# A hybrid decoder step on eight cores: MLP norm transposed by DMA, four moves in the middle stage

## The chip, the cores and the metric

The kernel runs on all 8 cores of one Trainium2 chip. Each core has TensorE (PE, matmuls), VectorE (DVE), ScalarE (ACT), GpSimd (POOL) and SyncE (SP, which here only issues transfers), and 16 DMA engines that all queues share. PE writes its results to eight PSUM banks; everything else lies in SBUF. The time is that of the slowest core, in microseconds of the device; the number given for a kernel is the median of several runs.

## The reference

One layer of a decoder that has attention heads and a convolution side by side, cut to what matters here:

```python
xn = rms_norm(h, norm_mix);  q, k, v, a, b = split(xn @ w_in)
attn = sliding_window_attention(rope(q), rope(k), v, sinks)      # window 128, 16 heads, 4 kv heads
u    = a * sigmoid(b)                                            # gated conv input
conv = silu(layer_norm(depthwise_conv31(u) + b_dw))
h    = h + concat(attn, conv) @ w_out
h    = h + relu(rms_norm(h, norm_mlp) @ w_up) ** 2 @ w_down
y    = rms_norm(h, norm_final)                                   # also returned: new k/v caches, conv states
```

The model width is 2048, the MLP's 8192. There are 4 prompts of 2048 tokens (with 16 learned tokens ahead) and 128 sequences of 8 new tokens.

## The kernel before

Each core has half a prompt (8 blocks of 128 tokens), 16 short sequences (block 9) and a halo block 0 of earlier tokens, and all weights; no core waits for another. Each engine has its own program, written out by hand in order; semaphores join them, and each `wait_ge` names one. A wait holds up everything behind it on its engine. Stages, in order:

1. *q/k/v projections.* 28 items (`qitems`). PE multiplies (L456), ACT copies, DVE rotates, PE transposes (L483) out of banks 2 and 3, ACT copies the transposed block to `QT` or `KT` (L899). Items take banks 0 and 1 in turn.
2. *Middle stage.* A list (`MID`) interleaves three things. For each of 8 channel tiles `c` and three token groups: a gate matmul (`pe_gate`, L499) and a value matmul (`pe_value`, L511), over banks 0 to 2 in turn; ACT takes the gate's tanh, DVE multiplies. The conv of the tile before (`pe_conv`, L537): three groups of 32 small matmuls against diagonal tiles, all in bank 3, which DVE empties into `yT` (`dve_y`, L1237). And steps of the attention (scores, softmax on DVE and ACT, values, small transposes such as L606). The conv reads `MT`, four shifted copies of the gated tile `UT`, which SP makes with 16 transfers per channel tile (`sp_shift`, L1663).
3. *Output projection.* 72 groups of 8 matmuls (`pe_out`, L670), first the attention half of `w_out` for all blocks, then the conv half; DVE adds each bank to the residual `h` (`dve_out`, L1385), which SP loads in quarters of 512 columns, the first one in two parts (`sp_h`, L1667). PE takes a bank again only when DVE has added the group four before. The conv of the last channel tile and the LayerNorm's six sums (`pe_ln`, L644) stand between these groups. POOL loads the weights, converting to bf16, into two buffers in turn (`pool_load_w`).
4. *MLP norm.* In the last 18 groups, a block's two last groups follow each other. ACT squares, DVE sums, ACT takes the root, DVE scales the block into one of three row buffers (`dve_norm`, L1109), PE transposes it in 16 pieces (`pe_norm_tr`, L439), DVE and ACT copy these to `xT2` (L1144, L868).
5. *MLP.* A first up projection (12 groups of 16 matmuls, `pe_up`, L684, four for each three blocks), then a long stretch of up and down products (L696, L712, L777), and the final norm.

The first up groups wait until DVE has made all 72 adds, since they take the same banks. While they run, DVE forms sums of `xT2` (`dve_S`) for the products that follow.

Of the kernel before, what the change touches and what calls it, by code (L numbers as in the profile page):

```python
# [11 lines left out]
D = 2048  # L12
# [8 lines left out]
def build_nc():  # L21
# [36 lines left out]
    with es:  # L58
# [40 lines left out]
        xnb_b = xnb + [alloc("xnb2b", [128, D], BF16)]  # L99
        sqscr = [alloc("sqscr%d" % i, [128, 512], BF16) for i in range(2)]  # L100
# [183 lines left out]
        d_y = sem("d_y")  # L284

# [108 lines left out]

        def Hview(ut):
            return ut[:, 1056:1664].rearrange("p (s j) -> p s j", j=38)
# [10 lines left out]
        LN_PE = {7 + 2 * j: (j // 2, j % 2) for j in range(6)}  # L407
        LN_DVE = {11: [("v", 0, 0)], 14: [("v", 1, 0)], 18: [("v", 2, 0)]}
        for j in range(12):
            LN_DVE.setdefault(11 + 2 * j, []).append(("c" if j < 6 else "s", (j % 6) // 2, j % 2))  # L410
# [75 lines left out]
        def pe_gate(e, c, tg):  # L486
# [16 lines left out]
        def pe_value(e, c, tg):  # L503
# [11 lines left out]
        def pe_conv(e, c, g):  # L515

            bank, dg = PB[(4, 5, 4)[g] if c == 7 else 3], diag[c % 2]
            e.wait_ge(s_diag, c + 1)
            e.wait_ge(d_m, 256 * (c + 1))
            if c < 7:  # L520
# [194 lines left out]
        def pe_pair(e, s_, ft, j):  # L715
# [5 lines left out]
            else:  # L721
                e.wait_ge(s_ur, 12)
                e.wait_ge(s_evd, evd_after(18))
                e.wait_ge(s_eva, eva_after(18))
# [56 lines left out]
        def pe_program(e):  # L781
# [5 lines left out]
            for i in range(nq + 3):  # L787
                if i == 2:
# [15 lines left out]
            for what, c, tg in MID:  # L804
                if what == "g":
# [11 lines left out]
            for i in range(72):  # L817
                if i > 0:
                    pe_out(e, i)
                if i == 5:  # L820
# [4 lines left out]
                dg, b = OUT[i]  # L825
                if i >= 54 and dg == 3 and b >= 3:
                    pe_norm_tr(e, 10 + b - 3, xnb_b[(b - 2) % 3])
            for q in range(12):
                pe_up(e, q)
                if q in (1, 2):  # L830
                    pe_norm_tr(e, 16 + q, xnb_b[(7 + q) % 3])
# [185 lines left out]
        def act_program(e):  # L1017
# [46 lines left out]
            for i in range(36, 72):  # L1064
                dg, b = OUT[i]
                if dg == 2 and b >= 4:
                    act_norm_ev(e, 10 + b - 4, xT2, b - 4)
# [4 lines left out]
            act_norm_ev(e, 16, xT2, 6)  # L1072
            for n in range(12):
# [4 lines left out]
                if n in (1, 2):  # L1078
                    act_norm_ev(e, 16 + n, xT2, 6 + n)
# [148 lines left out]
        def dve_y(e, c, g):  # L1228
            bank, n = PB[(4, 5, 4)[g] if c == 7 else 3], 512 if g < 2 else 128
# [161 lines left out]
        def dve_S(e, which, half_):  # L1391

            r = slice(4 * half_, 4 * half_ + 4)
            if which == 0:
                if half_ == 0:
                    e.wait_ge(s_evd, evd_after(17))
                    e.wait_ge(s_eva, eva_after(17))
# [12 lines left out]
        def dve_T(e, which, s_, ft, j):  # L1410
# [9 lines left out]
            else:  # L1420
                e.wait_ge(s_tr, 76)
# [57 lines left out]
        def dve_program(e):  # L1479
# [35 lines left out]
            for i in range(72):  # L1515
                if i == 4:
                    dve_y(e, 7, 0)
                elif i == 5:
# [3 lines left out]
                if i >= 54 and dg == 3 and b >= 4:  # L1522
                    dve_norm_ev(e, 10 + b - 4, xT2, b - 4)
# [17 lines left out]
            e.wait_ge(s_tr, 4 * 16)  # L1541
            dve_norm(e, 18, hb(9), xnb_b[9 % 3][:].rearrange("p (d n) -> p d n", d=4), 20 + 18, g4())
            dve_norm_ev(e, 16, xT2, 6)
            for n in range(12):
# [6 lines left out]
                if n in (1, 2):  # L1551
                    dve_norm_ev(e, 16 + n, xT2, 6 + n)
# [72 lines left out]
        def pool_program(e):  # L1625
# [26 lines left out]
            for t in range(7, len(wtiles)):  # L1652
                pool_load_w(e, t)
# [16 lines left out]
        def sp_program(e):  # L1670
# [26 lines left out]
            sp_h(e, 0, 1, 5, d_h[0])  # L1697
            sp_shift(e, 7, (0, 1))
            sp_h(e, 0, 5, 10, d_h[4])
# [173 lines left out]
```

## Time and profile before

| | |
|---|---|
| time, median of 3 runs | 1484.56 us (1482.52 to 1487.12) |
| profiled execution | 1482.5 us; span of its slowest core 1481.0 us |
| spans of the 8 cores | 1472.8 to 1481.0 us, granted clock 0.990 to 0.994 |
| busy: PE, DVE, ACT, POOL | 1431.1, 781.2, 336.6, 81.5 us |
| DMA | mean 101 GB/s; 295 GB/s in the slice of 370 to 407 us |
| weight load of 2048 KB, issue to landing, median | `w_out` 16.8 us, `w_up` 15.4 us |
| stages, by PE's timeline | q/k/v to 144 us, middle stage to 369, output projection to 523, first up projection to 558, MLP to the end |

All times are microseconds from the start of the span. The profile follows one execution on its slowest core. "Idle before" in a row of the timeline is time in which that engine stood, with what released it. Consecutive like instructions are merged into one row, xN; a line number is that of the kernel before. PE's matmuls are pipelined, so the modelled end of a row lies a little behind the start of the next.

### The profile page before, as it was taken

What the parts mean: (1) busy time and instruction counts of PE and PEld (TensorE: products, weight loads), DVE (VectorE), ACT (ScalarE), POOL (GpSimd) and SP (SyncE); (2) the same over time, 40 slices, a digit from 0 to 9 for tenths busy, and PEclk for the clock granted to TensorE, in tenths of its full rate; (3) what the DMA queues carried; (4) which work ended last, traced back from release to release, by engine and by line L of the source; (5) the groups of instructions that cost most, each with busy time, mean ns of one, the idle gap of its engine ahead of it and who ended that gap; (6) DMA issues with size and microseconds to landing.
All of it is one profiled execution on the core that took longest, in us unless ns stands there. A gap on an engine that the chain in (4) does not pass through costs nothing.

```text
span 1481.0 us, 24482 instructions; the slowest of 8 cores (1472.8 to 1481.0 us)
## 1 busy us (share of the span) xinstructions
PE 1431.1 (97%) x8280; PEld 691.0 (47%) x8280; DVE 781.2 (53%) x1442; ACT 336.6 (23%) x730; POOL 81.5 (6%) x85
## 2 busy tenths in 40 slices
PE   5999999999899999999999999999999999999997
PEld 3544545555344454444444444444444444444443
DVE  4722677777285765445445445445435435534556
ACT  4722322322354531011002002002101101100245
POOL 0010000000000000000000000000000000000042
PEclk9999999999999999999999999999999999999999
DMA  9985572835953336564354346334533543345346
GB/s 281 202 129 71 95 109 59 147 73 105 295 152 58 58 58 126 84 126 97 65 90 74 58 62 110 58 57 76 95 58 57 91 80 58 57 82 89 58 101 240
DMA packets 95912, 149.59 MB, mean 101 GB/s; under 512 B 4273, under 2 KB 59313, under 8 KB 93393
## 3 DMA queue, kind: packets, MB, share of 16 engines
q0 software_dynamic: 76048, 91.85, 39.4%
q1 hardware_dynamic: 19090, 54.80, 12.1%
q8 instruction: 73, 1.20, 0.3%
q10 hardware_dynamic: 656, 1.38, 0.3%
q14 instruction: 45, 0.37, 0.1%
HBM read 215.61 MB, written 15.99 MB: 156 GB/s over the span
## 4 chain that ended last, share of the span: by engine, by line
PE 90%; DMA 3%; DVE 3%; issue 2%; ACT 1%; SPq 1%; DVEq 0%; ACTq 0%
PE pb L777 25%; PE pb L712 19%; PE sc L777 8%; PE pb L670 8%; PE pb L456 6%; PE sc L712 5%; PE pb L499 4%; PE pb L511 4%; PE pb L696 3%; PE pb L684 2%; DMA xs<-xin 1%; DMA h<-xin 1%; PE pb L537 1%; SPq L1663 1%; PE sc L439 1%
## 5 line engine op out<-in xcount | busy, mean ns | idle before, releaser
L777 PE MATMUL pb<-W,AM 128*128 128x512 bf16 x1728 | 384.7, 379 | 0.0
L777 PEld LDWEIGHTS pb<-W,AM 128*128 128x128 bf16 x1728 | 169.1, 98 | 203.9
L1477 DVE TENSOR_TENSOR h<-h,pb 128x512 f32<-128x512 f32 x216 | 148.5, 687 | 201.2 <-PE pb L777 201.1
L777 PE MATMUL sc<-W,AM 128*128 128x512 bf16 x576 | 136.1, 379 | 0.0
L969 ACT ACTIVATE r<-pb 128x512 f32<-128x512 f32 x15 | 9.0, 597 | 478.0 <-PE pb L696 478.0
L712 PE MATMUL pb<-xT,TB 128*128 128x512 bf16 x480 | 113.4, 379 | 0.0
L456 PE MATMUL pb<-W,xT 128*128 128x512 bf16 x416 | 94.0, 379 | 1.3 <-ACT xT L868 1.0
L777 PEld LDWEIGHTS sc<-W,AM 128*128 128x128 bf16 x576 | 56.4, 98 | 68.0
L1477 DVE TENSOR_TENSOR h<-h,sc 128x512 f32<-128x512 f32 x72 | 49.5, 688 | 67.5 <-PE sc L777 67.5
L712 PE MATMUL pb<-xT,W 128*128 128x512 bf16 x360 | 85.0, 379 | 0.0
L712 PE MATMUL pb<-SA,TB 128*128 128x512 bf16 x360 | 85.0, 379 | 0.0
L1385 DVE TENSOR_TENSOR h<-h,pb 128x512 f32<-128x512 f32 x72 | 49.0, 685 | 51.1 <-PE pb L670 40.2
L712 PEld LDWEIGHTS pb<-xT,TB 128*128 128x128 bf16 x480 | 47.0, 98 | 56.6
L499 PE MATMUL pb<-xT,W 128*128 128x384 bf16 (+1 forms) x384 | 71.9, 343 | 0.9 <-ACT QT L899 0.9
L670 PE MATMUL pb<-W,QT 128*128 128x512 bf16 x288 | 66.1, 389 | 5.5 <-DVE h L1385 5.4
L924 ACT ACTIVATE Pb<-sc,negm 128x128 bf16<-128x128 f32 (+1 forms) x144 | 42.9, 380 | 114.6 <-DVE negm L1279 108.8
L511 PE MATMUL pb<-xT,W 128*128 128x384 bf16 (+1 forms) x384 | 68.2, 331 | 0.0
L670 PE MATMUL pb<-W,ATc 128*128 128x512 bf16 x288 | 63.3, 379 | 0.2
L1425 DVE TENSOR_TENSOR TB<-W 128x1024 bf16<-128x1024 bf16 x60 | 41.2, 687 | 39.2 <-PE pb L712 29.3
L996 ACT ACTIVATE R<-pb 128x512 f32<-128x512 f32 x30 | 17.9, 597 | 189.0 <-PE pb L712 189.0
L456 PEld LDWEIGHTS pb<-W,xT 128*128 128x128 bf16 x416 | 39.5, 98 | 44.6 <-issue 1.9
L857 ACT ACTIVATE sqscr<-h 128x512 bf16<-128x512 f32 x72 | 45.3, 630 | 49.6 <-DVE h L1477 28.1
(190 smaller groups left out, 1628.3 us busy)
## 6 DMA issues: line engine op xcount, KB each, us to landing
W<-w_up POOLq DMA_DIRECT2D x16, 2048.0 KB, 15.4
W<-w_down POOLq DMA_DIRECT2D x16, 2048.0 KB, 14.7
MT<-UT SPq DMA_DIRECT2D x120, 104.0 KB, 2.4
xs<-xin SPq DMA_DIRECT2D x10, 1024.0 KB, 11.6
W<-w_in POOLq DMA_DIRECT2D x8, 1024.0 KB, 15.6
W<-w_out POOLq DMA_DIRECT2D x4, 2048.0 KB, 16.8
y<-h SPq DMA_DIRECT2D x8, 1024.0 KB, 4.7
h<-xin SPq DMA_DIRECT2D x3, 2304.0 KB, 13.9
```

What stands on the lines that cost most here:

```text
L456: ins = e.matmul(PB[k][:], xT[:, kc, b * 128:(b + 1) * 128], Wt[:, kc, :], start=(kc == 0), stop=(kc == 15))
L499: ins = e.matmul(PB[(2 * i) % 3][:, 0:t1_ - t0], Wt[:, kc, o:o + 128], xT[:, kc, t0:t1_], start=(kc == 0), stop=(kc == 15))
L511: ins = e.matmul(PB[(2 * i + 1) % 3][:, 0:t1_ - t0], Wt[:, kc, o:o + 128], xT[:, kc, t0:t1_], start=(kc == 0), stop=(kc == 15))
L670: ins = e.matmul(PB[OB[i]][:], lhs, Wt[:, c, (dg % 2) * 512:(dg % 2) * 512 + 512], start=(c == 0), stop=(c == 7))
L696: ins = e.matmul(PB[6][:], xT2[:, kc, 1024:1152], W[(T_MLP + ft) % 2][:, kc, :], start=(kc == 0), stop=(kc == 15))
L712: ins = e.matmul(PB[bank][:], wt[:, kc, :], act[:, kc, :], start=(first and kc == 0), stop=(kc == 7), skip_group_check=True)
L777: ins = e.matmul(PB[DB[i % 4]][:], AM[:, c, (b - 1) * 128:b * 128], Wt[:, c, (dg % 2) * 512:(dg % 2) * 512 + 512], start=(c == 0), stop=(c ...
L857: e.activation(out=scr, in_=h[:, dg, blk - 1, :], func=AF.Square, scale=float(1.0 / np.sqrt(D)), accum_out=sqp[:, 9 * (n // 36) + blk - 1, ...
L924: ins = e.activation(out=Pb[k][:, i, 0:nk], in_=S4[:, i, 0:nk], func=AF.Exp, scale=0.125, bias=negm[k][:, i:i + 1])
L1385: e.tensor_tensor(out=hv, in0=hv, in1=PB[OB[i]][:], op=ALU.add).then_inc(s_oh, 1)
L1425: e.tensor_tensor(out=TB[which][:], in0=in0[:, :, :], in1=in1[:, :, :], op=ALU.subtract).then_inc(s_T[which], 1)
L1477: e.tensor_tensor(out=hv, in0=hv, in1=PB[DB[i % 4]][:], op=ALU.add).then_inc(s_dh, 1)
```

## The change

Five edits:

- *First gate group.* `pe_gate(0, 0)` moves from the middle stage into the last round of the q/k/v loop, ahead of the transposes of the last item, and waits only for bank 0 to be emptied; the waits for the last item go to the value matmul behind it.
- *Conv bank.* The third conv group of a channel tile goes to bank 1 (channel tiles 0 to 5) or 2 (channel tile 6) instead of 3, so it waits for the tanh that empties bank 1, not for DVE. A later value matmul that takes that bank waits for DVE's `dve_y`.
- *Residual.* SP issues the second part of the first quarter directly behind the first, ahead of its 8 copies for the last conv (ACT issues the other 8); POOL holds the second `w_out` tile until that part has landed.
- *Last conv.* It stands behind seven output groups instead of six, the LayerNorm's work two groups later.
- *MLP norm.* The transposes on PE and the copies on DVE and ACT go. SP issues for each block one transposing transfer from its row buffer to `xT2`. There are five row buffers, two of them in the place of `QT`; four of the nine blocks wait for an earlier transfer before they take its buffer again. The up projection, the sums and the first products wait for the transfers.

```diff
+        xnq = [alloc("xnq%d" % i, [128, D], BF16, at=offs["QT"] + i * D * 2) for i in range(2)]
+        xn9 = [xnb_b[1], xnb_b[2], xnq[0], xnq[1], xnb_b[0], xnb_b[1], xnb_b[2], xnq[0], xnb_b[0]]
+        FREE9 = {5: 0, 6: 1, 7: 2, 8: 4}
...
+        def conv_bank(c, g):
+            if c == 7:
+                return PB[(4, 5, 4)[g]]
+            return PB[3] if g < 2 else PB[1] if c < 6 else PB[2]
...
-        LN_PE = {7 + 2 * j: (j // 2, j % 2) for j in range(6)}
+        LN_PE = {9 + 2 * j: (j // 2, j % 2) for j in range(6)}
...
@@ def pe_gate
+            elif i == 0:
+                e.wait_ge(s_qc, qc_after[-2])
+                e.wait_ge(s_rm, 2 * (nq - 1))
@@ def pe_value
+            if i % 3 == 0 and i >= 6:
+                e.wait_ge(s_y, i - 3)
...
+            if i == 0:
+                e.wait_ge(s_qc, qc_after[-1])
+                e.wait_ge(s_rm, 2 * nq)
@@ def pe_conv
-            if c < 7:
+            if c < 6 and g == 2:
+                e.wait_ge(s_sig, 3 * c + 6)
+            elif c == 6 and g == 2:
+                e.wait_ge(s_u, 24)
+            elif c < 7:
@@ def pe_up
-            e.wait_ge(s_evd, evd_after(9 + 3 * (tg + 1)))
-            e.wait_ge(s_eva, eva_after(9 + 3 * (tg + 1)))
+            for i in range(3 * tg, 3 * tg + 3):
+                e.wait_ge(d_tr[i], 16)
@@ def pe_program
+                if i == nq + 2:
+                    pe_gate(e, 0, 0)
...
-                if i == 5:
+                if i == 6:
                     for g in range(3):
                         pe_conv(e, 7, g)
...
-                if i >= 54 and dg == 3 and b >= 3:
-                    pe_norm_tr(e, 10 + b - 3, xnb_b[(b - 2) % 3])
@@ def dve_program
-                if i >= 54 and dg == 3 and b >= 4:
-                    dve_norm_ev(e, 10 + b - 4, xT2, b - 4)
...
-                        elif b >= 5:
-                            e.wait_ge(s_tr, 4 * (10 + b - 4))
-                        dve_norm(e, 10 + b - 2, hb(b - 1), xnb_b[(b - 1) % 3][:].rearrange(
+                        elif b - 2 in FREE9:
+                            e.wait_ge(d_tr[FREE9[b - 2]], 16)
+                        dve_norm(e, 10 + b - 2, hb(b - 1), xn9[b - 2][:].rearrange(
@@ def pool_program
+                if t == 8:
+                    e.wait_ge(d_h[4], 16)
                 pool_load_w(e, t)
@@ def sp_program
             sp_h(e, 0, 1, 5, d_h[0])
+            sp_h(e, 0, 5, 10, d_h[4])
             sp_shift(e, 7, (0, 1))
-            sp_h(e, 0, 5, 10, d_h[4])
...
+            for i in range(9):
+                e.wait_ge(s_xn, 11 + i)
+                e.dma_start_transpose(out=xT2[:, :, i * 128:(i + 1) * 128],
+                                      in_=xn9[i][:]).then_inc(d_tr[i], 16)
```

PE's order at the end of the q/k/v projections (`qb` is the rotated item, `W_60` and `W_59` the two weight buffers), before and then now; line numbers are each kernel's own:

```order
L456 MATMUL pb<-W_59,xT 128x512 x16
L483 MATMUL pb<-ident,qb_103 128x128 x4
L456 MATMUL pb<-W_59,xT 128x512 x16
L483 MATMUL pb<-ident,qb_104 128x128 x4
L483 MATMUL pb<-ident,qb_105 128x128 x4
L483 MATMUL pb<-ident,qb_103 128x128 x4
L499 MATMUL pb<-xT,W_60 128x384 x16
```

The same place now:

```order
L465 MATMUL pb<-W_59,xT 128x512 x16
L492 MATMUL pb<-ident,qb_105 128x128 x4
L465 MATMUL pb<-W_59,xT 128x512 x16
L492 MATMUL pb<-ident,qb_106 128x128 x4
L492 MATMUL pb<-ident,qb_107 128x128 x4
L511 MATMUL pb<-xT,W_60 128x384 x16
L492 MATMUL pb<-ident,qb_105 128x128 x4
```

The gate group, the 128x384 row, stands ahead of the last item's four transposes instead of behind them.

SP's order at the last shifted copies and the residual, before and now:

```order
L1663 DMA MT<-UT_110 32x1664 x16
L1667 DMA h<-xin 128x4x512
L1663 DMA MT<-UT_111 32x1664 x8
L1667 DMA h<-xin 128x5x512
L1667 DMA h<-xin 128x9x512
L1703 DMA ncs<-uo 8x1024 x16
```

The same place now:

```order
L1673 DMA MT<-UT_112 32x1664 x16
L1677 DMA h<-xin 128x4x512
L1677 DMA h<-xin 128x5x512
L1673 DMA MT<-UT_113 32x1664 x8
L1677 DMA h<-xin 128x9x512
L1713 DMA ncs<-uo 8x1024 x16
```

The second part of the first quarter (128x5x512) stands ahead of the 8 copies for the last conv.

PE's order from the conv half of the output projection into the norm and the up projection; before, up to the second block's transposes, and now, through the whole up projection (the 128x384 row) to the first MLP products:

```order
L670 MATMUL pb<-W_60,ATc 128x512 x144
L670 MATMUL pb<-W_59,ATc 128x512 x48
L439 MATMUL sc<-ident,xnb_63 128x128 x8
L439 MATMUL pb<-ident,xnb_63 128x128 x8
L670 MATMUL pb<-W_59,ATc 128x512 x16
L439 MATMUL sc<-ident,xnb2b 128x128 x8
L439 MATMUL pb<-ident,xnb2b 128x128 x8
L670 MATMUL pb<-W_59,ATc 128x512 x16
```

The same place now:

```order
L691 MATMUL pb<-W_60,ATc 128x512 x144
L691 MATMUL pb<-W_59,ATc 128x512 x144
L705 MATMUL pb<-xT_97,W_60 128x384 x192
L717 MATMUL pb<-W_59,xT_97 128x512 x16
L733 MATMUL pb<-xT_97,W_59 128x512 x8
L733 MATMUL pb<-SA_130,TB_133 128x512 x8
```

The transposes (`ident`, L439) between the output groups are gone; 144 matmuls follow each other on each weight buffer.

## Rows read from the trace of the kernel before

**Rows 1.** chain that ended last, by engine (the page's part 4)
```profile
PE 90%; DMA 3%; DVE 3%; issue 2%; ACT 1%; SPq 1%; DVEq 0%; ACTq 0%
```

**Rows 2.** waits of PE: us in total, times, longest us
```profile
PE pb L537 <- DVE yT L1237: 8.8, 7, 2.5
```

**Rows 3.** timeline, end of q/k/v: start, us, instruction [idle before, releaser]
```profile
142.51 0.38 PE L483 MATMUL pb<-ident,qb 128*128 128x128 bf16 x4 [1.61 <-DVE qb L1175]
143.84 4.44 PE L499 MATMUL pb<-xT,W 128*128 128x384 bf16 x16 [0.95 <-ACT QT L899]
148.21 0.23 PE L562 MATMUL sc<-KT,QT 64*128 64x128 bf16 x1
152.12 2.76 PE L499 MATMUL pb<-xT,W 128*128 128x384 bf16 x16
...
143.10 0.60 ACT L899 ACTIVATE QT<-pb 128x512 bf16<-128x512 bf16 x1 [0.92 <-PE pb L483]
```

**Rows 4.** middle stage: three rows of PE's timeline, two of the chain
```profile
201.60 4.95 PE L499 MATMUL pb<-xT,W 128*128 128x384 bf16 x16
...
284.19 0.67 PE L537 MATMUL pb<-MT,diag 128*32 128x128 bf16 x32 [1.13 <-DVE yT L1237]
...
286.00 0.27 PE L606 MATMUL pb<-ident,Ob 128*128 128x128 bf16 x2 [0.48 <-DVE QT L1324]
...
280.39 0.22 DVE UT L1219
...
285.57 0.29 DVE QT L1324
```

**Rows 5.** timeline, output projection; last row: stretch's busy, PEclk, DMA, GB/s
```profile
363.44 0.88 POOL L1600 DMA_DIRECT2D W<-w_out  x1 [36.11 <-PE pb L511]
...
364.02 0.44 SPq L1667 DMA_DIRECT2D h<-xin  x1
...
381.38 2.48 DVE L1385 TENSOR_TENSOR h<-h,pb 128x512 f32<-128x512 f32 x4 [9.48 <-DMA h<-xin]
...
382.21 5.93 PE L670 MATMUL pb<-W,QT 128*128 128x512 bf16 x16 [5.44 <-DVE h L1385]
...
388.07 4.12 PE L537 MATMUL sc<-MT,diag 128*32 128x512 bf16 x96
...
392.13 3.63 PE L670 MATMUL pb<-W,QT 128*128 128x512 bf16 x16
...
396.42 1.46 PE L644 MATMUL pb<-yb,ones 128*128 128x384 bf16 x8 [0.66 <-ACT yb L941]
...
380.00:384.00 4.00, 1.79 (x5) 0.71 (x6) 2.48 (x4) 0.00 (x0) 0.00 (x0) 0.51 1.11 275
```

**Rows 6.** timeline, MLP norm and up projection: DVE's rows, then PE's
```profile
494.63 0.68 DVE L1385 TENSOR_TENSOR h<-h,pb 128x512 f32<-128x512 f32 x1
...
503.98 0.69 DVE L1385 TENSOR_TENSOR h<-h,pb 128x512 f32<-128x512 f32 x1 [0.70 <-PE pb L670]
...
504.85 2.35 DVE L1109 SCALAR_TENSOR_TENSOR xnb<-h,stat,gbc 128x2048 bf16<-128x2048 f32 x1
...
507.78 0.42 DVE L1144 COPY xT<-sc 128x512 bf16<-128x512 bf16 x1
...
452.56 41.60 PE L670 MATMUL pb<-W,ATc 128*128 128x512 bf16 x192
...
523.51 5.36 PE L684 MATMUL pb<-xT,W 128*128 128x384 bf16 x32
...
534.22 23.56 PE L684 MATMUL pb<-xT,W 128*128 128x384 bf16 x144
```

**Rows 7.** transfers: SP's copies in the timeline; then x, KB, us to landing
```profile
199.00 10.67 SPq L1663 DMA_DIRECT2D MT<-UT  x16
...
y<-h SPq DMA_DIRECT2D x8, 1024.0 KB, 4.7
...
h<-xin SPq DMA_DIRECT2D x1, 1024.0 KB, 17.2
```

More of the change, by code:

```diff
@@ L284, in build_nc @@
         d_y = sem("d_y")
+        d_tr = [sem("d_tr%d" % i) for i in range(9)]
         wtiles = [("qkv", i) for i in (2, 0, 1)] + [("ab", i) for i in range(4)] + [("oa", 0), ("oa", 1), ("oc", 0), ("oc", 1)]
@@ L406, in build_nc @@
         OB = [(6, 2, 3, 7)[i % 4] if i < 36 else i % 4 for i in range(72)]
-        LN_PE = {7 + 2 * j: (j // 2, j % 2) for j in range(6)}
-        LN_DVE = {11: [("v", 0, 0)], 14: [("v", 1, 0)], 18: [("v", 2, 0)]}
+        LN_PE = {9 + 2 * j: (j // 2, j % 2) for j in range(6)}
+        LN_DVE = {13: [("v", 0, 0)], 16: [("v", 1, 0)], 20: [("v", 2, 0)]}
         for j in range(12):
-            LN_DVE.setdefault(11 + 2 * j, []).append(("c" if j < 6 else "s", (j % 6) // 2, j % 2))
+            LN_DVE.setdefault(13 + 2 * j, []).append(("c" if j < 6 else "s", (j % 6) // 2, j % 2))
         def dve_groups(n):
@@ L515, in pe_conv @@
         def pe_conv(e, c, g):
-            bank, dg = PB[(4, 5, 4)[g] if c == 7 else 3], diag[c % 2]
+            bank, dg = conv_bank(c, g), diag[c % 2]
             e.wait_ge(s_diag, c + 1)
             e.wait_ge(d_m, 256 * (c + 1))
-            if c < 7:
+            if c < 6 and g == 2:
[3 more added lines that the diff above has]
+            elif c < 7:
                 if 3 * c + g > 0:
@@ L804, in pe_program @@
             for what, c, tg in MID:
-                if what == "g":
+                if (what, c, tg) == ("g", 0, 0):
+                    continue
+                elif what == "g":
                     pe_gate(e, c, tg)
@@ L1065, in act_program @@
                 dg, b = OUT[i]
-                if dg == 2 and b >= 4:
-                    act_norm_ev(e, 10 + b - 4, xT2, b - 4)
                 e.wait_ge(s_oh, i + 1)
@@ L1071, in act_program @@
                     act_sqrt(e, 10 + b - 1, 20 + 2 * b)
-            act_norm_ev(e, 16, xT2, 6)
             for n in range(12):
@@ L1228, in dve_y @@
         def dve_y(e, c, g):
-            bank, n = PB[(4, 5, 4)[g] if c == 7 else 3], 512 if g < 2 else 128
+            bank, n = conv_bank(c, g), 512 if g < 2 else 128
             e.wait_ge(s_cm, 3 * c + g + 1)
@@ L1395, in dve_S @@
                 if half_ == 0:
-                    e.wait_ge(s_evd, evd_after(17))
-                    e.wait_ge(s_eva, eva_after(17))
+                    for i in range(8):
+                        e.wait_ge(d_tr[i], 16)
                 ins = e.tensor_tensor(out=SA[0][:, r, :], in0=A21[:, r, :], in1=A22[:, r, :], op=ALU.add)
@@ L1420, in dve_T @@
             else:
-                e.wait_ge(s_tr, 76)
+                for i in range(9):
+                    e.wait_ge(d_tr[i], 16)
             if which == 3:
@@ L1515, in dve_program @@
             for i in range(72):
-                if i == 4:
+                if i == 5:
                     dve_y(e, 7, 0)
-                elif i == 5:
                     dve_y(e, 7, 1)
@@ L1550, in dve_program @@
                                 op=ALU.mult).then_inc(s_ua, 1)
-                if n in (1, 2):
-                    dve_norm_ev(e, 16 + n, xT2, 6 + n)
                 if 4 <= n < 10:
@@ L1714, in sp_program @@
             e.dma_start(out=gbc[:], in_=gains_d[1].partition_broadcast(128)).then_inc(d_gbc, 16)
+            for i in range(9):
+                e.wait_ge(s_xn, 11 + i)
+                e.dma_start_transpose(out=xT2[:, :, i * 128:(i + 1) * 128],
+                                      in_=xn9[i][:]).then_inc(d_tr[i], 16)
             wwait(e, T_MLP + 2)
```

12 lines of the change are left out of this document (2 added, 10 removed).

## Prediction

> **What bounds the kernel now.** I read the chain of waits first: 90% of it is PE, so only time in which PE stands, or work that PE does, can be won [rows 1]. Next I read PE's own waits, to find where it stands, then the timeline of each place that the diff touches, to find what comes last there, and the transfers last. There are four places. At the end of the q/k/v projections PE stands twice, 1.61 us and 0.95 us, and its first gate group then takes 4.44 us where the next one takes 2.76 [rows 3]. In the middle stage PE waits for DVE before the conv's third group, 8.8 us in 7 waits [rows 2]. Behind the fourth group of the output projection it stands 5.44 us for the residual, whose first quarter lands 17 us after its issue; the two groups that follow take 5.93 us where two take 3.63 [rows 5]. Where the MLP norm begins, PE transposes rows between its groups, but DVE is busy nearly as long [rows 6]. Everything behind 558 us is untouched.
>
> That a stop costs more than itself is in the rows: after the 5.44 us the granted clock is 0.51 of full speed, the lower of PE's two levels (1.2 of 2.4 GHz), and two groups lose 5.93 - 3.63 = 2.3 us [rows 5]; in the middle stage, 16 matmuls after a stop take 4.95 us against 2.76, a loss of 2.2 us [rows 3, 4].
>
> **The change part by part.**
>
> *First gate group.* It needs neither the last q block's copy nor its transposes, so it can start when the transposes ahead of it end: 142.51 - 1.61 = 140.90. At full clock it ends 2.76 us later, at 143.66. The last four transposes (0.38) follow, then the ACT copy that the scores need, which starts 0.21 us after them, takes 0.60, and is picked up by PE 0.14 us later, as in the trace: 144.99. The scores started at 148.21, so this gives 3.2 us [rows 3]. The bounds are 0 (the 2.56 us of stops stay and the clock falls all the same) and the whole gate group, 148.21 - 143.84 = 4.4.
>
> *Conv bank.* The third conv group of a channel tile no longer waits for DVE to empty bank 3. The 8.8 us are not the gain. After the conv's third group PE does a few small products and waits again, for DVE, at 286.00: that wait ends with DVE's copy at 285.57, and the chain runs back through DVE without a break to the gated product at 280.39, which only the value matmul holds up [rows 4]. DVE's order does not change, so PE stands 1.13 us longer there instead. I take 0; the bounds are 0 and 8.8 us. The new waits (the gate's tanh ahead of the conv, DVE's emptying ahead of a value group two channel tiles on) lie on work that ended microseconds before.
>
> *First quarter of the residual and the conv behind seven groups.* Before, the 1024 KB for blocks 1 to 4 are issued at 364.02, half a microsecond behind a 2048 KB weight load that POOL issues at 363.44, and land by 381.38. Now POOL holds that weight load until the whole first quarter (1024 + 1280 KB) has landed, and SP issues the second part at once, in the time in which it waited for the conv, ahead of its 8 copies. PE needs the first add when its fourth group ends, at 382.21 - 5.44 = 376.77. At the 275 GB/s that the queues moved just then, 1.05 MB need 3.8 us and a start-up of some 2 us: landed by about 370. So the stop goes, and the lower clock with it: 5.44 + 2.3. The LayerNorm's first sum, now two groups further on, no longer waits 0.66 us for ACT. Sum 8.4 us [rows 5]. What is late next is the conv: three more groups, at 41.60 / 24 = 1.73 us each [rows 6], end at 376.77 + 5.19 = 381.96, and by then its 16 copies (1664 KB) must be there, 8 of them now behind 1280 KB more. 2304 + 1664 KB are 4.06 MB, at 275 GB/s 14.8 us; from about 366 this gives 380.8. It fits by one microsecond. Bounds: 0 to 8.4. The held weight load comes some 10 us later, at 374 for 364; it is wanted at the nineteenth group, which starts near 411 on this count, and the page has 17 us from issue to landing for such a load. The residual's later quarters stay behind the copies on SP's queue; DVE needs the second at the tenth group, PE three groups on, after 396.
>
> *Norm by DMA.* PE loses nine sets of 16 transposes, ACT and DVE lose their copies out of PSUM. The end of the output projection is then set by DVE: per block two adds, a reciprocal, the norm of 2.35 us and a small sum. From an add at 503.98 to the end of these at 507.78 are 3.80 us, against two PE groups of 3.46. Six blocks follow the add at 494.63: 494.63 + 22.8 + 0.69 = 518.12; PE starts the up projection 0.14 us later, at 518.26 instead of 523.51: 5.25 us [rows 6]. Its twelve groups at 23.56 / 9 = 2.62 us are 31.4 us; they took 534.22 + 23.56 - 523.51 = 34.27: 2.85 us. Against this, PE is done with its last output group at about 515 and stands over 3 us for DVE, so I charge one stop's clock loss, 2.2 us. Sum 5.9 us. The cover for all nine transfers (512 KB each, on SP's queue, one after another) is this stretch. Block b is normed at 494.63 + 3.8(b - 2) + 0.87 + 2.35, the first at 494.1, the last near 524. The up projection wants the last three at its ninth group, 518.26 + 2.2 + 8 x 2.62 = 541.4. With T us each, queued, nine are through at 494.1 + 9T, so T up to 5.2 us costs nothing and each further microsecond 9. The trace has no crossbar transfer. Nearest is a copy within SBUF on the same queue: 16 copies of 104 KB in 10.67 us, 3.3 us for 512 KB; the ends are 2.4 (output rows, 1024 KB in 4.7) and 8.6 (the 1024 KB of the residual in 17.2) [rows 7]. I take 3.3. SP has nothing else to do until 575 us, and the reused row buffers give a transfer over 10 us before DVE wants its buffer back.
>
> The Trainium skill (DMA: Bandwidth & Descriptors, "Latency and other measured facts") has 261 GB/s for a transposing DMA with a non-contiguous middle dimension; as an estimate from that page, 2.0 us for 512 KB, hidden as well. Another page of the Trainium skill (VectorE: DVE Perf Modes, "The three transpose paths") has 1309 ns for one 128x128 through the crossbar; sixteen in a row would be an estimated 20.9 us for a block, nine blocks would end near 682, and the time would be about 1608 us. No run here shows either yet; the copies of rows 7 lie close to the first.
>
> *Sum.* 3.2 + 0 + 8.4 + 5.9 = 17.5 us. The profiled execution took 1482.5 us and is the fastest of the three shown, whose median is 1484.56; 1482.5 - 17.5 = 1465.0, and with the 2.1 us of the median 1467.
>
> **The rivals.**
> - *The copies of the last channel tile come late.* For it: one microsecond of slack, and 1280 KB more ahead of half of them. Against it: the weight load is out of their way. If they land no earlier than before, by 388.07 at the latest, PE stands 6 us and loses the clock again: the 8.4 us are gone, 1476.
> - *The conv bank is worth its waits.* For it: 8.8 us is PE's longest row in its list of waits. Against it: the unbroken chain on DVE behind it. 17.5 + 8.8: 1458.
> - *The transposing transfers are too slow (slower than before).* Place: the ninth up group. At 8.6 us each nine end at 494.1 + 77.4 = 571.5, 30.1 us late: 1467 + 30 = 1497. It decides from T = 5.2 + 17.5/9 = 7.1 us. For it: nothing in the trace is such a transfer, and a weight load runs beside the last three. Against it: the plain copies take less than half of that, and the 17.2 us are those of a transfer that shared the queues with a weight load from its first microsecond.
> - *They are half hidden*, T between 5.2 and 7.1: between 1467 and 1484, no change at the upper end.
>
> **How the numbers follow.** Forecast 0.54, with its own range 1462 to 1472 (the gate 0 to 4.4, the clock loss 0 or 2.2). Late copies 0.13, conv bank 0.06, half hidden 0.13, too slow 0.14. A measurement of this kernel can tell about 0.3%, 4.5 us, from no change. Half of "half hidden" and the first three cases are clearly faster: 0.54 + 0.13 + 0.06 + 0.06 = 0.79; the rest of it is the same, 0.07; slower 0.14. The range takes in the late copies and leaves out the slow transfers and most of the conv bank's case: 1459 to 1478.
>
> **What would show it.** Right: the first gate group at 2.8 us directly behind the second-last transposes; PE's waits for DVE before the conv gone but a longer one before the small transposes behind it; no wait at the fifth output group and two groups in 3.6 us; the first up group about 3 us behind the last output group, at half clock; no wait for a transfer in the up projection. Wrong: PE waiting for the copies at the last conv, a wait for a transfer at the fifth or ninth up group, or DVE waiting for a row buffer; and a middle stage that is shorter by several microseconds between its first and last value group.

## The result and the profile after

The changed kernel takes 1469.81 us in the median of 4 runs (1468.98 to 1472.01), the one before 1484.14 (4 runs, 1482.52 to 1487.12): a ratio of 0.9906, 95% interval 0.989 to 0.9921. It is faster by 14.3 us, where 17.5 were forecast; the time lies in the range. The profiled execution took 1468.98 us, its slowest core 1467.4. In the experiments below, executions in which a die's cores show a lower granted clock and the time is longer are left out of every median and of the ratio, which has its 95% interval in brackets.

Where the time went is best seen by stages. The table is made from PE's timeline on each core, as the distance between the starts of the first matmul of two stages; each number is the median over the eight cores, in brackets the shortest and the longest core.

| stage | before | after | difference | forecast |
|---|---|---|---|---|
| start to the first scores | 147.3 | 144.1 | 3.2 | 3.2 |
| middle stage | 220.3 | 220.3 | 0.0 | 0 |
| attention half of the output projection | 82.2 [80.1, 84.0] | 76.3 [74.6, 79.0] | 5.9 | 8.4 |
| conv half, to the first up group | 70.9 [70.9, 71.0] | 65.6 [65.6, 65.6] | 5.3 | 5.25 |
| first up projection | 34.1 [34.1, 34.3] | 33.4 [32.7, 36.4] | 0.7 | 0.65 |
| MLP to the end | 923.4 | 923.3 | 0.0 | 0 |

One row misses in its size, the attention half. The last but one agrees in the median and hides two errors of opposite sign; its spread over the cores, 3.7 us for 0.2, shows it. All rows of the trace below are of the slowest core, number 1, where no other is named.

The end of the q/k/v projections, in the timeline (start, us, instruction, idle before and releaser):

```profile
140.18 0.61 PE L492 MATMUL pb<-ident,qb 128*128 128x128 bf16 x8
140.63 2.76 PE L511 MATMUL pb<-xT,W 128*128 128x384 bf16 x16
...
144.67 0.21 PE L583 MATMUL sc<-KT,QT 64*128 64x128 bf16 x1 [1.05 <-ACT QT L917]
```

Against [rows 3]: the gate group starts where the transposes end, without a stop, and takes 2.76 us for 4.44. The scores start at 144.67 instead of 148.21.

PE's waits (us in total, times, longest):

```profile
PE sc L576 <- ACT Pb L942: 6.1, 6, 2.2
PE pb L627 <- DVE QT L1337: 4.0, 6, 0.8
```

The longest row of before, 8.8 us of the conv on DVE [rows 2], is gone. In its place PE waits six times for ACT's softmax and six times for the small transposes' input, about as long in all (10.1 us, where the conv's and the transposes' waits had 8.8 and 2.6). One of these places in the timeline, between two gate groups:

```profile
194.94 0.47 PE L576 MATMUL sc<-KT,QT 64*128 64x256 bf16 x4 [2.15 <-ACT Pb L942]
...
197.41 0.37 PE L627 MATMUL pb<-ident,Ob 128*128 128x128 bf16 x2 [1.45 <-DVE QT L1349]
...
198.05 4.68 PE L511 MATMUL pb<-xT,W 128*128 128x384 bf16 x16
```

The gate group behind the two stops takes 4.68 us, where one at full clock takes 2.76: the price of a stop that [rows 4] show at 201.60 (4.95) is paid here as well.

The output projection:

```profile
359.73 0.98 SPq L1677 DMA_DIRECT2D h<-xin  x2
...
361.81 5.52 SPq L1673 DMA_DIRECT2D MT<-UT  x8
...
367.13 10.52 PE L691 MATMUL pb<-W,QT 128*128 128x512 bf16 x48
...
376.58 0.69 DVE L1398 TENSOR_TENSOR h<-h,pb 128x512 f32<-128x512 f32 x1 [3.32 <-DMA h<-xin]
...
377.02 0.88 POOL L1608 DMA_DIRECT2D W<-w_out  x1 [55.37 <-DMA h<-xin]
...
380.07 4.14 PE L558 MATMUL sc<-MT,diag 128*32 128x512 bf16 x96 [2.42 <-DMA MT<-UT]
```

The 5.44 us stop at the fifth group [rows 5] is gone: 48 matmuls run through in 10.52 us, at full clock. A new stop of 2.42 us stands before the last conv, for its copies. The conv behind it takes 4.14 us, as it took 4.12 before, so this stop costs no clock. The windows of two stretches (us, busy time by engine, granted clock, DMA share, GB/s) show what the queues moved meanwhile:

```profile
360.00:364.00 4.00, 3.23 (x67) 2.44 (x60) 2.54 (x8) 0.00 (x0) 0.00 (x0) 1.00 0.36 104
364.00:368.00 4.00, 3.78 (x31) 1.94 (x29) 2.84 (x8) 0.35 (x1) 0.00 (x0) 1.00 0.91 275
```

The 275 GB/s of the prediction are there, but only 4 us behind the issue.

The norm and the first up projection; the rows of SPq are the transposing transfers, each row the time for which SP's queue is held:

```profile
483.58 8.04 SPq L1727 DMA_TRANSPOSE xT<-xnb  x1
...
496.05 4.69 SPq L1727 DMA_TRANSPOSE xT<-xnq  x2
...
502.44 1.27 DVE L1398 TENSOR_TENSOR h<-h,pb 128x512 f32<-128x512 f32 x2
...
504.89 1.14 POOL L1614 DMA_DIRECT2D W<-w_up  x1 [29.94 <-PE pb L691]
...
506.23 1.27 DVE L1398 TENSOR_TENSOR h<-h,pb 128x512 f32<-128x512 f32 x2
...
507.00 12.65 SPq L1727 DMA_TRANSPOSE xT<-xnb2b  x1
...
507.65 20.96 PE L705 MATMUL pb<-xT,W 128*128 128x384 bf16 x128 [3.30 <-DVE h L1398]
...
519.75 7.60 SPq L1727 DMA_TRANSPOSE xT<-xnq  x1
...
529.54 1.23 DVE L1411 TENSOR_TENSOR SA<-xT 128x2048 bf16<-128x2048 bf16 x1 [7.15 <-DMA xT<-xnq]
...
532.01 12.24 PE L705 MATMUL pb<-xT,W 128*128 128x384 bf16 x64 [3.40 <-ACT rtmp L1092]
```

DVE's adds now follow each other at 3.79 us, and PE stands 3.30 us before its first up group: DVE ends the output projection, as forecast (3.80, over 3) [rows 6]. The transfers do not stay hidden on this core. The one issued 2 us behind the weight load, at 507.00, takes 12.65 us on SP's queue and the next 7.60, where two of them together had taken 4.69. DVE then stands 7.15 us for the eighth block, in front of its sums `SA`; these stand ahead of the products that empty ACT's two `rtmp` buffers, so ACT cannot empty PE's banks, and PE waits 3.40 us at its ninth group. A transfer lands later than its row ends: DVE's wait for the eighth, whose row ends at 527.35, ends at 529.54. On cores 3, 5, 6 and 7 PE's ninth group waits for the ninth transfer itself, 0.6 to 1.8 us; cores 0, 2 and 4 do not wait.

The chain that ended last, by engine, answers to [rows 1]:

```profile
PE 90%; DMA 3%; DVE 3%; SPq 2%; issue 1%; ACT 1%; ACTq 0%; DVEq 0%
```

PE is still 90% of it. SP's queue has 2% for 1%: the transposing transfers now lie on the chain.

### The profile page after: what moved, and what is told of

Its sections match the earlier page's. It is cut to its first block, busy times and chain, and to the rows that moved or that the text cites. A ratio compares the mean times of both kernels' runs of the same rounds, so it can differ in the third digit from the quotient of the medians.

```text
span 1467.4 us, 24147 instructions; the slowest of 8 cores (1459.9 to 1467.4 us)
## 1 busy us (share of the span) xinstructions
PE 1419.7 (97%) x8136; PEld 683.3 (47%) x8136; DVE 776.7 (53%) x1433; ACT 323.8 (22%) x703; POOL 81.6 (6%) x85
## 4 chain that ended last, share of the span: by engine, by line
PE 90%; DMA 3%; DVE 3%; SPq 2%; issue 1%; ACT 1%; ACTq 0%; DVEq 0%
PE pb L796 25%; PE pb L733 19%; PE sc L796 8%; PE pb L691 7%; PE pb L465 6%; PE sc L733 5%; PE pb L511 5%; PE pb L528 4%; PE pb L717 4%; DMA xs<-xin 1%; SPq L1727 1%; PE pb L558 1%; DMA MT<-UT 1%; PE pb L705 1%; DMA xT<-xnq 1%
```

## The experiments

"Kernel before" and "changed kernel" are the two of above; stage lengths are medians over the cores, made as in the table.

### Each part alone

Three kernels take one part out of the change and set it into the kernel before; the fourth takes the whole norm by DMA. The kernel before took 1484.72 us beside them. Each of the first three diffs is a part of the one in the section on the change.

*The gate group alone.*

```diff
+                if i == nq + 2:
+                    pe_gate(e, 0, 0)
...
-                if what == "g":
+                if (what, c, tg) == ("g", 0, 0):
+                    continue
+                elif what == "g":
```

> The kernel before with the first gate group alone moved ahead of the last item's transposes. Theory: each part's gain is what its own stage shows between the two traces; here the scores start 3.5 us earlier (144.7 for 148.2) and all behind keeps it: 3.5 us, about 1481. Rival: the middle stage is bound by DVE, which takes part of it back at its first long chain (187 to 201 us): 1 us or less at the end of the middle stage.

1483.24 us, ratio 0.9978 (0.996 to 0.9996): 1.5 us by the medians, 3.3 by the ratio. Its gate group takes 2.76 us, directly behind the transposes, as in the rows shown of the whole change. The first scores start 3.8 us earlier in the median. The time in which these start varies between cores and executions by a few microseconds (142.0 to 145.7 in the kernels that have the edit, 143.6 to 148.2 in those that have not), so 3.2 is borne out to a microsecond, not better.

*The conv bank alone.*

```diff
-            bank, dg = PB[(4, 5, 4)[g] if c == 7 else 3], diag[c % 2]
+            bank, dg = conv_bank(c, g), diag[c % 2]
```

> The kernel before with the conv's third group alone in another bank. Theory: DVE's chain behind the wait is unbroken, so PE's wait only moves to the scores and the small transposes; the output projection starts 0 to 1 us earlier, no change that can be measured (1483 to 1485). Rival: the 8.8 us of waits go: the output projection starts 6 to 9 us earlier, about 1477.

1484.85 us, ratio 1.0001 (0.9986 to 1.0017); the middle stage takes 220.7 us for 220.3. PE's waits show where the 8.8 us went:

```profile
PE sc L566 <- ACT Pb L935: 6.0, 6, 2.1
...
PE pb L617 <- DVE QT L1335: 4.0, 6, 0.8
```

The first row is not among the waits of before at all, the second had 2.6 us there. Freeing one bank moves the wait to the next product of the same chain over DVE and ACT: worth nothing, by a run of its own.

*The residual, the held weight load and the conv behind seven groups, alone.*

```diff
-                if i == 5:
+                if i == 6:
...
+                if t == 8:
+                    e.wait_ge(d_h[4], 16)
...
+            sp_h(e, 0, 5, 10, d_h[4])
             sp_shift(e, 7, (0, 1))
-            sp_h(e, 0, 5, 10, d_h[4])
```

> The kernel before with the residual's order, the held weight load and the conv behind seven groups alone. Theory: the 5.4 us stop, the lower clock behind it (2.3) and the 0.7 us of the LayerNorm go, and 2 to 3 us of a wait for the copies of the last conv come: 5 to 7 us less at the twentieth output group, about 1478. Rival: the wait for the copies belongs to the earlier start that the gate group gives; alone the copies are there: 8.4 us, about 1476.

1484.08 us, ratio 0.9989 (0.9974 to 1.0004). The attention half takes 76.7 us for 82.2, a gain of 5.6 that repeats the 5.9 of the whole change; in the total it is not seen. In the profiled execution the slowest core's MLP took 932 us instead of 923, behind everything that this edit touches, and the middle stage ahead of it took 221.9 us for 220.3; whether that hid the gain in the other runs too is not shown. PE waits for the copies on five of eight cores, 1.7 to 2.9 us, in the timeline of core 5:

```profile
379.77 4.13 PE L537 MATMUL sc<-MT,diag 128*32 128x512 bf16 x96 [1.83 <-DMA MT<-UT]
```

So the new stop belongs to this part, and not to the earlier start of the gate group ahead of it.

*The norm by DMA alone* (the changed kernel without the other three parts; its diff is theirs turned round).

> The kernel before with the norm's transposes by DMA alone. Theory: the up projection starts 5.3 us earlier, and 2 to 3 us are lost in it to a wait for the eighth transfer and the lower clock behind it: about 3 us less at the first MLP product, 1481 to 1482. Rival: the transfers were late in the changed kernel only because the weight loads had moved closer to them; alone there is no such wait and the gain is 5 to 8 us, 1477 to 1479.

1482.47 us, ratio 0.9978 (0.9955 to 1.0). The conv half shrinks to 65.63 us, as in the whole change. The up projection takes 32.1 to 38.9 us by core, median 35.6, which is longer than before. On four cores PE waits 3.8 to 4.3 us for `rtmp`; core 4:

```profile
515.23 12.72 SPq L1705 DMA_TRANSPOSE xT<-xnb2b  x1
...
528.03 8.84 SPq L1705 DMA_TRANSPOSE xT<-xnq  x1
...
541.54 3.81 PE L688 MATMUL pb<-xT,W 128*128 128x384 bf16 x13 [4.31 <-ACT rtmp L1071]
```

Late transfers are a matter of this part, then, with or without the others.

By stages the four parts are worth 3.8, 0, 5.6 and 3.8 us (the last is conv half and up projection together, 101.2 for 105.0), 13.2 in all; by their ratios 8 us in all, where the whole change has 14. In their profiled executions the middle stage is longer than in the kernel before by 1.0, 0.3, 1.6 and 2.6 us in the median, though the last of these edits lies wholly behind it. On every core of theirs on which it takes 222 us or more, PE waits in it, 0.3 to 2.0 us, for the shifted copies of a channel tile. One execution of each kernel was profiled, so whether this is what the totals lack is not shown.

### What makes the transposing transfers late

*The changed kernel again*, to see how much it varies, beside the next three kernels (the kernel before took 1485.70 us there).

> The changed kernel as it is, on this chip, as the measure for the runs beside it. Both theories: 0.988 to 0.992 of the kernel before; by stages over the eight cores 82 to 76 us in the attention half of the output projection, 70.9 to 65.6 in the conv half, up projection 32.7 to 36.4 us on single cores.

1473.18 us, ratio 0.992 (0.9898 to 0.9941). Attention half 77.3, up projection 32.9 (32.2 to 34.0): the waits are there, on other cores, for the copies on all eight (0.4 to 3.9 us), for a transfer on two (0.8 us).

*The weight load behind the transfers.* POOL holds the `w_up` load until the eighth transfer has landed.

```diff
                 if t == 8:
                     e.wait_ge(d_h[4], 16)
+                elif t == 12:
+                    e.wait_ge(d_tr[7], 16)
```

> The changed kernel with the second up tile's weight load held until the eighth transposing transfer has landed. Theory: transfers 7 and 8 are slow (12.7 and 7.6 us on SP for 2.1 to 2.5) because that weight load fills the DMA queues; without it the up projection takes 31.2 to 31.6 us on every core, no wait for a transfer or for DVE in it, 2 to 5 us less on the slowest core: 1466 where the changed kernel has 1470. Rival: the transfers are slow by themselves, in a queue behind each other; the waits stay and the held weights come late on top (a wait for weights at 538 us or later), same or slower than the changed kernel.

1470.86 us, ratio 0.9899 (0.9883 to 0.9914). No core waits for a transfer or for `rtmp` any more. In the total this does not show clearly: the executions spread from 1468.65 to 1474.03, those of the changed kernel beside it from 1470.49 to 1480.58, and in the profiled execution the slowest core lost 6 us in the MLP and the next one 5 us in the middle stage, both of which the edit does not touch. Core 4, the last three transfers and the load behind them:

```profile
503.83 2.01 SPq L1729 DMA_TRANSPOSE xT<-xnb2b  x1
505.17 34.09 PE L705 MATMUL pb<-xT,W 128*128 128x384 bf16 x192 [3.30 <-DVE h L1398]
...
507.62 1.93 SPq L1729 DMA_TRANSPOSE xT<-xnq  x1
...
510.70 1.85 SPq L1729 DMA_TRANSPOSE xT<-xnb  x1
512.48 1.14 POOL L1614 DMA_DIRECT2D W<-w_up  x1 [40.01 <-DMA xT<-xnq]
```

The same three transfers hold the queue for 2.01, 1.93 and 1.85 us instead of the 12.65, 7.60 and 2.06 of the rows of core 1 above, and land 4.3 us behind their issue instead of 20.8, 9.7 and 4.3. The cause of the wait is shown, by this run and by the next, which takes the hold out again: the weight load beside them. What one of them moves when nothing runs beside it is seen in a window behind the first of these rows:

```profile
505.80:507.60 1.80, 1.80 (x7) 0.87 (x6) 1.80 (x2) 0.11 (x2) 0.00 (x0) 0.50 1.11 203
```

The Trainium skill (DMA: Bandwidth & Descriptors, "Latency and other measured facts") has 261 GB/s for a transposing DMA with a non-contiguous middle dimension, by which 512 KB are an estimated 2.0 us. The window has 203 GB/s, an estimated 2.6 us, so the rate is somewhat lower here. The Trainium skill's 1309 ns for one 128x128 (VectorE: DVE Perf Modes, "The three transpose paths") is no rate for a queue of them: sixteen landed 4.3 us behind their issue here.

The up projection was expected near 31.4 us on every core and takes 32.9 in the median, as in the changed kernel beside it. Only core 5 has the short one:

```profile
506.45 31.36 PE L705 MATMUL pb<-xT,W 128*128 128x384 bf16 x192 [3.30 <-DVE h L1398]
```

The stop of 3.30 us is the same on all cores, the group behind it is not. The windows of the changed kernel (us of the window, busy time by engine, then the granted clock) show it on cores 1 and 7:

```profile
508.00:512.00 4.00, 4.00 (x26) 2.42 (x25) 3.50 (x4) 1.08 (x4) 0.00 (x0) 1.00 0.73 84
...
508.00:512.00 4.00, 4.00 (x14) 1.95 (x13) 3.50 (x4) 0.20 (x1) 0.00 (x0) 0.50 0.98 112
```

Core 1 keeps the full clock behind the stop (1.00, 26 matmuls), core 7 is granted the lower of the two levels (0.50, 14 matmuls). Where the clock falls it costs 32.9 - 31.2 = 1.7 us.

*Best version without that hold* (its other two edits stand below): the same question where PE starts the up projection earlier.

```diff
-                elif t == 12:
-                    e.wait_ge(d_tr[7], 16)
```

> The best version (SP's order of before, up projection in banks 4 to 7, weight load of w_down behind the transposing transfers) without the last of the three: the weight load runs beside the last transposing transfers again. Theory (the weight load is what makes those transfers late): PE or ACT waits for a transfer in the up projection on four to six cores, the transfers issued beside the load take 7 to 13 us, and conv half and up projection together take 95 to 98 us in the median for 93.4 with the hold. Rival (the stop ahead of the up projection made them late, and that is gone): 93 to 94 us, no such wait.

1475.25 us, ratio 0.9924 (0.9901 to 0.9947; the kernel before 1485.22 beside it). Conv half and up projection take 100.4 us for 93.4 with the hold, more than expected, and all eight cores wait, 2.2 to 7.3 us. Core 6:

```profile
502.87 1.14 POOL L1615 DMA_DIRECT2D W<-w_up  x1 [29.94 <-PE pb L691]
504.30 13.25 SPq L1728 DMA_TRANSPOSE xT<-xnb2b  x1
...
530.08 6.79 PE L703 MATMUL sc<-xT,W 128*128 128x384 bf16 x32 [6.96 <-ACT rtmp L1093]
```

### What makes the copies late

*SP's copies ahead of the second part of the residual's first quarter again.* The hold of the weight load and the rest stay.

```diff
-            sp_h(e, 0, 5, 10, d_h[4])
             sp_shift(e, 7, (0, 1))
+            sp_h(e, 0, 5, 10, d_h[4])
```

> The changed kernel with the 8 copies of the last conv again ahead of the residual's second part on SP's queue. Theory: these copies waited behind 1280 KB of the residual; PE's wait at the last conv (0.7 to 2.6 us on five of eight cores) goes, and the attention half of the output projection is 1 to 2 us shorter there. Rival: all 16 copies share the queues with the residual whatever the order on SP; the wait stays within half a microsecond, and the residual's second part, later by the copies' issue of 5 us, makes PE wait for DVE's fifth add instead.

1468.70 us, ratio 0.9894 (0.9872 to 0.9915). No core waits for the copies, and the attention half takes 74.5 to 74.9 us on all eight, where the changed kernel has 74.6 to 79.0. The copies in flight (KB each, us from issue to landing), first in the changed kernel, then here, each on its slowest core; behind them core 1 here:

```profile
MT<-UT SPq DMA_DIRECT2D x8, 104.0 KB, 10.8
MT<-UT ACTq DMA_DIRECT2D x8, 104.0 KB, 11.5
...
MT<-UT SPq DMA_DIRECT2D x8, 104.0 KB, 5.1
MT<-UT ACTq DMA_DIRECT2D x8, 104.0 KB, 5.3
...
376.54 4.12 PE L558 MATMUL sc<-MT,diag 128*32 128x512 bf16 x96
```

ACT's eight copies, which stand on a queue of their own, gain as much as SP's. The residual's second part, now issued last, makes DVE wait on seven cores, 3.4 to 4.6 us, with no stop of PE behind it.

*The small transfers behind the copies held back.* In the changed kernel some 4.6 MB move until the copies have landed, 0.5 MB more than the prediction counted, which is as much as `ncs<-uo` carries.

```diff
             e.wait_ge(s_uos, 2)
+            e.wait_ge(d_m, 2048)
```

> The changed kernel, in which SP waits for all copies of the last channel tile before it issues the 16 small transfers ncs<-uo (0.5 MB); the residual's second quarter stays where it is. In the changed kernel 4.6 MB are moved until those copies land, 4.06 MB of it counted in the prediction. Theory A (the small transfers take the half megabyte of difference from the copies): no wait for the copies at the last conv above 0.8 us on any core, attention half 74.6 to 75.3 us in the median for 76.3. Theory B (the copies are late because of what stands ahead of them on SP's queue, or because of the second quarter behind them): the waits stay at 0.7 to 2.6 us on about five cores, attention half 76 to 77.

The attention half takes 76.7 us and six cores wait 1.1 to 3.2 us: theory A falls. The up projection waited up to 8.7 us for a transfer in this kernel, which this edit does not touch, and the total, 1476.41 us (ratio 0.9959, 0.9936 to 0.9981; the kernel before 1482.46), carries that.

*Everything behind the copies held back*, the residual's second quarter too.

```diff
             sp_shift(e, 7, (0, 1))
+            e.wait_ge(d_m, 2048)
             sp_h(e, 1, 1, 10, d_h[1])
```

> The changed kernel, in which SP waits for all copies of the last channel tile before it issues the residual's second quarter (2304 KB) and the small transfers behind it: nothing that stands behind the copies can share the engines with them. Theory A (what is issued behind the copies delays them): no wait for the copies at the last conv above 0.5 us on any core. Theory B (only what stands ahead of them on SP's queue counts, ACT's 8 copies among the queues that share): waits of 0.7 to 2.6 us stay on about five cores. By either, the second quarter comes some 12 us later, at about 405 instead of 395 us, and PE then waits for it: 3 to 7 us at the thirteenth or fourteenth output group, so that the attention half is longer than in the changed kernel, 78 to 84 us.

1478.21 us, ratio 0.9972 (0.9959 to 0.9984); the attention half takes 83.3 us. Core 7:

```profile
361.32 0.98 SPq L1677 DMA_DIRECT2D h<-xin  x2
...
380.73 4.14 PE L558 MATMUL sc<-MT,diag 128*32 128x512 bf16 x96 [1.49 <-DMA MT<-UT]
...
407.60 3.57 PE L691 MATMUL pb<-W,QT 128*128 128x512 bf16 x8 [9.66 <-DVE h L1398]
```

With nothing behind them the copies still come 19.4 us after the residual's issue, and six cores wait for them, 0.5 to 2.9 us. What is issued ahead of them makes them late, those on ACT's queue too; what is issued behind them does not. The second quarter's delay costs 3.4 to 9.7 us, on some cores more than expected.

*The weight load not held.* SP's new order stays.

```diff
-                if t == 8:
-                    e.wait_ge(d_h[4], 16)
```

> The changed kernel without POOL's wait ahead of the second w_out tile: that weight load runs beside the residual's first quarter again; SP's new order stays. Theory (it is the held weight load that removed the 5.4 us stop, not SP's order): the first quarter lands some 17 us after its issue as it did before, PE stands 4 to 7 us at the fifth output group on every core, and the attention half of the output projection takes 80 to 84 us for 76.3 in the changed kernel; the total is 4 to 7 us above it. Rival (issuing the second part early is enough, or the copies ahead of the load matter more): no wait for the residual above 1 us, 75 to 78 us, the total within 2 us of the changed kernel's.

1482.51 us, ratio 0.9994 (0.997 to 1.0019; the kernel before 1485.22). The attention half takes 88.2 us, more than expected and more than the 82.2 of before. PE now stops twice, on core 5:

```profile
360.46 0.88 POOL L1608 DMA_DIRECT2D W<-w_out  x1 [39.67 <-PE pb L528]
...
378.73 6.94 PE L691 MATMUL pb<-W,QT 128*128 128x512 bf16 x24 [4.94 <-DVE h L1398]
...
390.42 6.71 PE L558 MATMUL sc<-MT,diag 128*32 128x512 bf16 x96 [4.75 <-DMA MT<-UT]
```

So the gain of this part is the hold on POOL's queue. SP's new order without it makes the stage 6 us longer than in the kernel before, and with the hold it costs 1.5 us against the old order.

### Both put right, and the banks

*The best version*: the weight load behind the transfers, SP's old order, and the up projection in banks 4 to 7, so that its first groups need not wait for DVE's last adds.

```diff
-                ins = e.matmul(PB[n % 4][:, 0:384], W[T_MLP % 2]
+                ins = e.matmul(PB[4 + n % 4][:, 0:384], W[T_MLP % 2]
...
-            else:
-                e.wait_ge(s_oh, 72)
```

(The wait for the 72 adds now stands before the first MLP product, and ACT reads the other banks.)

> Both of these, and the up projection in banks 4 to 7, which the transposes left free, so that it need not wait for DVE's 72 adds. Theory: 3.3 us of PE's stop ahead of the up projection go as well; conv half and up projection together 62.5 + 31.4 = 94 us from the first conv-half group to the first MLP product, where the changed kernel has 98 to 102: 1460 to 1463. Rival: the stop only moves behind the first up groups, since DVE is the slower engine there: 97 us or more, 1465.

1464.94 us, ratio 0.9863 (0.9845 to 0.9881), faster than both kernels; the changed kernel took 1473.18 beside it. Conv half and up projection together take 93.4 us, where the changed kernel has 99.0 and 98.5 in its two profiled executions and the one with the hold alone 98.5. That is the theory's 94; the total is above its 1460 to 1463, and why is not shown. The stop before the first up group is gone on seven cores and down to 0.78 us on the slowest, and the two groups behind it take 5.36 us, as at full clock:

```profile
504.00 5.36 PE L703 MATMUL sc<-xT,W 128*128 128x384 bf16 x32 [0.78 <-DMA xT<-xnq]
```

## Why the prediction was right and where it was wrong

*First gate group: right.* Place, length (2.76 us) and gain are as worked out; 144.99 was forecast for the scores, 144.67 came.

*Conv bank: right in the 0, not in the place.* Its waits went and others took their place; the rival that counted 8.8 us for them falls with the run of this edit alone. The prediction had the small transposes stand 1.13 us longer each; their six waits grew from 2.6 to 4.0 us in all, and most of the rest, 6.1 us, is a wait of the scores for ACT's softmax that it did not name.

*Residual: right in mechanism, 2.5 us too much.* The stop of 5.44 us, the lower clock behind it and the LayerNorm's wait are gone. Where the copies are in time the stage takes 74.8 us; core 7, whose rows were the base of the sum, had 83.5, and the difference of 8.7 answers to the 8.4. The median core had 82.2, as its stop was shorter (2.9 to 6.2 us over the cores, 4.3 in the median): 1.3 us of the miss are the choice of core 7, and 1.5 are late copies (76.3 for 74.8). The step that failed is "It fits by one microsecond". The sum had 2 us of start-up and 14.8 us at 275 GB/s, 16.8 us from the issue to the last copy. It took 20.3 us on core 1, where the queues moved 239 to 281 GB/s in the stretches between 364 and 380 us but only 104 in the four microseconds ahead of that, and some 4.6 MB in all for the 4.06 MB that were counted. It took 19.4 us on core 7 of the kernel in which nothing follows the copies, and there the windows show what the sum lacked:

```profile
361.32:364.00 2.68, 2.68 (x69) 1.99 (x58) 1.66 (x5) 0.00 (x0) 0.00 (x0) 1.00 0.29 28
364.00:378.00 14.00, 13.00 (x76) 6.29 (x74) 6.27 (x15) 1.08 (x2) 0.00 (x0) 1.00 1.02 274
378.00:379.60 1.60, 1.24 (x6) 0.39 (x4) 0.39 (x1) 0.00 (x0) 0.88 (x1) 1.00 0.53 125
```

The rate is the forecast one. The start-up took 2.7 us for 2, the last 0.2 MB 1.6 us, and PE started 1.1 us behind the last bytes, at 380.73; the sum had no term for that end. So the late copies, a rival with 0.13, came with 2.4 us rather than its 6, on five cores, and beside the forecast instead of in its place. Nor does the early second part buy anything: with the old order PE did not wait for the first quarter either.

*Norm, the end by DVE: right.* 5.3 us for 5.25, with adds 3.79 us apart.

*Norm, the transfers: the step that failed is T.* 3.3 us each was taken from plain copies [rows 7], the same for all nine. Alone they hold SP's queue for 1.8 to 2.6 us (the last three in the kernel with the load held, all cores), beside a `w_up` load for 6.8 to 12.7 in the changed kernel. Such a load runs beside the seventh and eighth; the first took 8.04 us, 10 us behind the load before. The prediction saw that load ("a weight load runs beside the last three") and the 8.6 us of the residual beside such a load, and put both only into the chance of a rival. On core 1 the nine filled SP's queue from 483.58 to 529.50, 5.1 us in the mean, right at the bound of 5.2 at which the prediction has them begin to cost. The half-hidden rival (0.13) thus came true by a small part, 0.6 to 3.4 us on five cores. It came at the place that the prediction names, PE's ninth group, on four of them; on core 1, the slowest, by a link that it lacked: the first to need the eighth block there are DVE's sums, ahead of the products that free ACT's buffers.

*Norm, the clock: mis-sized.* 2.2 us were charged for the 3.30 us stop. It cost 1.7 where the clock fell and nothing where it did not, as on core 1. This and the transfers cancel in the median, by luck: 33.4 us where 31.4 + 2.2 = 33.6 were forecast.

*Sum.* The medians of the stages give 3.2 + 0 + 5.9 + 5.3 + 0.7 = 15.1 us. The time is that of the slowest core, and in the profiled execution that one has both new waits, 2.4 and 3.4 us: its span fell by 13.6 us, the median of the runs by 14.3. Two of the prediction's own signs of being wrong came, a wait for the copies at the last conv and one for a transfer at the ninth up group; the time lies in the range because both are short.

## What to carry to other kernels

A transfer's price is that of its neighbours on the engines: take the duration of a row that had the same company, and where a large load is free to move, hold it until the small, urgent transfers have landed, as the two best edits here do. A landing time that is worked out to within a microsecond of the need is no cover: the slowest of eight cores sets the time, and here five of them waited. Removing the longest wait of an engine is worth nothing while the chain behind it, on other engines, stays as long.

## What the runs showed of the hardware that was not expected

- A transposing transfer of 128x2048 bf16 holds SP's queue for 1.8 to 2.6 us when nothing runs beside it, and for 6.7 to 15.3 us when it is the first or second behind a weight load of 2048 KB that is converted on its way (seventh and eighth transfer, but for one core of one kernel). In the changed kernel these two land 9.7 to 22.2 us behind their issue, alone 4.3 to 5.1.
- The same stop of 3.30 us before the same instruction is followed by the lower clock on some cores (0.50 over the next four microseconds on core 7) and by the full one on others (1.00 on core 1) of one execution.
- How soon copies of 104 KB land goes by what was issued ahead of them, on other queues too. From issue to landing SP's eight for the last conv took (median of the eight, range over the cores): 5.0 to 5.4 us with 1024 KB of the residual ahead of them; 9.4 to 10.8 us with 2304 KB of it; 10.7 to 12.6 us with 1024 KB and the `w_out` load (the kernel before); 14.6 to 18.6 us with 2304 KB and that load.
